# A hybrid decoder layer on one core: sigmoid gates on ScalarE, stores of one step moved, two orders of work changed, output projection in two pairs of banks

## The diff under test

There are five groups of edits. (1) The gate of `glu` is taken by one Sigmoid on ACT from the bank; before, ACT took Exp and DVE added one and took a reciprocal over 128x576. A one-element Exp on ACT stands before the softmax of steps 0 and 1, two taps of the convolution move from before step 0 into it and its neighbourhood, and two small loads are issued one tile earlier. (2) The six stores of step 4 stood between two loads of values; the four of keys and convolution states go behind the key loads of the same step, the two of values into step 5. (3) In the heads' steps a few instructions change places on DVE and ACT: the turn of key chunk 7, the reciprocal of the deviations, the exponentials of the fourth head, the sigmoids of the normalized convolution and their product. (4) The output projection alternates between two pairs of banks, the sample tile (t = 4) comes before the second half of tile 3, and the last step's output goes from its own bank straight into `mixT`. (5) The halves of the up projection are 256 and 320 tokens in place of 288 and 288, and four banks change places.

```diff
+        MIXED = [(0, 0), (0, 1), (1, 0), (1, 1), (2, 0), (2, 1), (3, 0), (4, 0), (4, 1), (3, 1)]
+        PLACE = (0, 1, 2, 4, 3)
+        FH = 256
...
                 load_v(8 * b + 5)
-                if b == 4:
+                load_v(8 * b + 6)
+                if b == 5:
                     sp.wait_ge(s["v2_home"], 4)
                     sp.wait_ge(s["vs_put"], 1)
                     sp.dma_start(rows("v_p"), vP[:, 0:4, :]).then_inc(s["stored_v"], 16)
-                    sp.dma_start(a["v_s"][0].rearrange("b t h d -> (b t) (h d)"), vP[0:TS, 4, :]).then_inc(s["stored_cv"], 16)
-                    sp.wait_ge(s["knat_put"], TT)
-                    sp.dma_start(rows("k_p"), kNat[:, :, :]).then_inc(s["stored_k"], 16)
-                    sp.dma_start(a["k_s"][0].rearrange("b t h d -> (b t) (h d)"), kNs[0:TS, :]).then_inc(s["stored_ks"], 16)
-                    sp.wait_ge(s["glun_put"], 2)
-                    sp.dma_start(a["cv_p"][0, 0], cvT[0][0:CW - 1, :]).then_inc(s["stored_cv"], 16)
-                    sp.dma_start(a["cv_s"][0][:, CW - 1 - NT:CW - 1, :], cvT[1][0:TS, :]).then_inc(s["stored_cv"], 16)
-                load_v(8 * b + 6)
+                    sp.dma_start(a["v_s"][0].rearrange("b t h d -> (b t) (h d)"), vP[0:TS, 4, :]).then_inc(s["stored_v"], 16)
                 if b < NB - 2:
                     load_k(8 * b + 17)
                     load_k(8 * b + 18)
...
+                if b == 4:
+                    sp.wait_ge(s["knat_put"], TT)
+                    sp.dma_start(rows("k_p"), kNat[:, :, :]).then_inc(s["stored_k"], 16)
+                    sp.dma_start(a["k_s"][0].rearrange("b t h d -> (b t) (h d)"), kNs[0:TS, :]).then_inc(s["stored_ks"], 16)
+                    sp.wait_ge(s["glun_put"], 2)
+                    sp.dma_start(a["cv_p"][0, 0], cvT[0][0:CW - 1, :]).then_inc(s["stored_cv"], 16)
+                    sp.dma_start(a["cv_s"][0][:, CW - 1 - NT:CW - 1, :], cvT[1][0:TS, :]).then_inc(s["stored_cv"], 16)
...
-        bank8 = [OB, SM, TB0, TB1, SC0, SC1, Z0, Z1]
+        bank8 = [OB, SM, TB0, TB1, Z0, Z1, SC0, SC1]
+        mix_banks = [(Z0, Z1), (SC0, SC1)]
...
             def turn_out(b):
                 pe.wait_ge(s["o_norm"], b + 1)
-                if b == NB - 1:
-                    pe.wait_ge(s["h2_raw"], 3)
-                pe.transpose(TB0[:, 0:P], oN[:, :], ident).then_inc(s["ot_done"], 1)
+                pe.transpose((SM if b == NB - 1 else TB0)[:, 0:P], oN[:, :], ident).then_inc(s["ot_done"], 1)
...
             def mix_half(t, nh, part):
                 m = tok(t)
-                if part == 0 and t:
-                    pe.wait_ge(s["t1_put"], 2 * (t - 1) + nh + 1)
+                bank = mix_banks[t % 2][nh]
+                if part == 0:
+                    if t == 1:
+                        pe.wait_ge(s["nb_ready"], 3 * NB)
+                        pe.wait_ge(s["s_put"], 4 * NB)
+                    elif t:
+                        pe.wait_ge(s["t1_put"], 2 * (t - 2) + nh + 1)
...
-                            ins = pe.matmul(Z[nh][64 * x:64 * x + 64, :], mixT[:, 4 * x + k, TP_:TOK],
...
+                            ins = pe.matmul(bank[64 * x:64 * x + 64, :], mixT[:, 4 * x + k, TP_:TOK],
...
-                    ins = pe.matmul(Z[nh][0:m, :], mixT[:, k, t * P:t * P + m],
+                    ins = pe.matmul(bank[0:m, :], mixT[:, k, t * P:t * P + m],
...
             def h2_tile(t):
                 m = tok(t)
-                pe.wait_ge(s["h2_ready"], t + 1)
+                pe.wait_ge(s["h2_ready"], PLACE[t] + 1)
...
             mix_half(3, 0, 0)
+            turn_out(NB - 1)
             mix_half(3, 0, 1)
-            turn_out(NB - 1)
+            h2_tile(2)
+            pe.wait_ge(s["mix_put"], 1)
+            pe.wait_ge(s["ot_put"], NB)
+            for n in range(4):
+                mix_half(4, n // 2, n % 2)
             mix_half(3, 1, 0)
             mix_half(3, 1, 1)
-            pe.wait_ge(s["ot_put"], NB)
-            h2_tile(2)
 
             def up_group(f, n):
                 half, u = n // 2, n % 2
+                cols = (slice(0, FH), slice(FH, TOK))[half]
                 if f >= 2:
                     pe.wait_ge(s["ux_put"], 4 * (f - 2) + n + 1)
+                elif f == 1 and half == 0:
+                    pe.wait_ge(s["m4_put"], u + 1)
+                elif f == 1:
+                    pe.wait_ge(s["t1_put"], 8 + u + 1)
                 for k in range(KC):
                     for j, (w, x) in enumerate(((wuhi[f % 2], h2hi), (wuhi[f % 2], h2lo), (wulo[f % 2], h2hi))):
-                        ins = pe.matmul(bank8[4 * (f % 2) + n][:, 0:HALF], w[:, k, u * P:(u + 1) * P],
-                                        x[:, k, half * HALF:(half + 1) * HALF], start=(k == 0 and j == 0),
+                        ins = pe.matmul(bank8[4 * (f % 2) + n][:, 0:cols.stop - cols.start], w[:, k, u * P:(u + 1) * P],
+                                        x[:, k, cols], start=(k == 0 and j == 0),
                                         stop=(k == KC - 1 and j == 2))
                 ins.then_inc(s["up_done"], 1)
 
-            pe.wait_ge(s["h2_put"], 6)
-            pe.wait_ge(s["den_inv"], NB)
+            pe.wait_ge(s["h2_put"], 4)
+            pe.wait_ge(s["ot_put"], NB)
             pe.wait_ge(s["wu_lo"], 1)
             up_group(0, 0)
             up_group(0, 1)
-            pe.wait_ge(s["mix_put"], 1)
-            for n in range(4):
-                mix_half(4, n // 2, n % 2)
-            h2_tile(3)
+            h2_tile(4)
             pe.wait_ge(s["wu_lo"], 2)
             up_group(1, 0)
+            h2_tile(3)
             up_group(1, 1)
-            h2_tile(4)
             pe.wait_ge(s["h2_put"], 2 * TT)
             for f in range(2):
                 up_group(f, 2)
@@ -978,7 +991,7 @@
...
+                    pe.wait_ge(s["ux_put"], 4 * FT_N - 1)
...
-                if t == 1:
+                if t == 0:
...
             def put_out(b):
                 act.wait_ge(s["ot_done"], b + 1)
-                act.activation(oT[:, b, :], TB0[:, 0:P], ACT.Copy).then_inc(s["ot_put"], 1)
+                if b < NB - 1:
+                    act.activation(oT[:, b, :], TB0[:, 0:P], ACT.Copy).then_inc(s["ot_put"], 1)
+                    return
+                for e in range(2):
+                    for x in range(2):
+                        row = slice(64 * e, 64 * e + 64)
+                        src = SM[row, 0:P].rearrange("p (g x h q) -> p g x h q", g=2, x=2, h=4)[:, :, x, 2 * x + e, :]
+                        dst = mixT[row, 0:HP, TP_ + b * NT:TOK].rearrange("p (g x) q -> p g x q", x=2)[:, :, x]
+                        ins = act.activation(dst, src, ACT.Copy)
+                ins.then_inc(s["ot_put"], 1)
 
             def gate_exp(i, half):
                 if i:
                     act.wait_ge(s["z1_put"], 2 * i)
                 act.wait_ge(s["z1_done"], 4 * i + half + 1)
-                act.activation(sig[:, half * HALF:(half + 1) * HALF], Z[half][:, 0:HALF], ACT.Exp,
-                               bias=nbg[:, i:i + 1], scale=-1.0).then_inc(s["g_exp"], 1)
+                act.activation(sig[:, half * HALF:(half + 1) * HALF], Z[half][:, 0:HALF], ACT.Sigmoid,
+                               bias=b_in[:, 16 + i:17 + i]).then_inc(s["g_exp"], 1)
...
-            taps(6)
+            taps(4)
             act.wait_ge(s["qk_done"], 1)
             act.activation(qkN[:, :], TB0[:, :], ACT.Copy).then_inc(s["qk_home"], 1)
...
             spread_q(1)
+            me.then(act.activation(small[:, 31:32], epsr, ACT.Exp))
             taps(3)
             exps(0)
...
                     taps(3)
+                elif b == 6:
+                    sigmoids()
                 put_scores(b + 1, 0)
...
-                    taps(7)
+                    taps(8)
                     put_scores(1, 3)
                     spread_q(2)
                     taps(3)
                     gate_exp(3, 0)
                     taps(3)
                     gate_exp(3, 1)
-                    taps(5)
+                    me.then(act.activation(small[:, 31:32], epsr, ACT.Exp))
+                    taps(6)
                     exps(1)
...
+                    p_exps(h + 3)
                     p_turned(h + 2)
-                    p_exps(h + 3)
...
                     p_turned(7)
-                    sigmoids()
                     put_scores(7, 1)
...
             h2_upper(0)
             mix_squares(2)
             row_root(2)
-            split_up(0)
             h2_upper(1)
             put_out(NB - 1)
+            split_up(0)
             h2_upper(2)
-
+            split_up(1)
+
+            mix_squares(4)
+            row_root(4)
             mix_squares(3)
             row_root(3)
-            split_up(1)
+            h2_upper(4)
             h2_upper(3)
-            mix_squares(4)
-            row_root(4)
-            h2_upper(4)
...
                     if half == 0:
-                        ins = act.activation(ux[:, f % 2, u, 2:2 + HALF], bk[:, 0:HALF], ACT.Copy)
```

(124 more changed lines are left out.)

## The program it belongs to

```python
h = _rmsnorm(x, g_pre_mix)
z = h @ w_in + b_in
q, k, v, cva, cvg = jnp.split(z, [D_ATTN, 2 * D_ATTN, 3 * D_ATTN, 3 * D_ATTN + D_CV], axis=-1)
...
attn = moba_fn(q, k, v)
glu = cva * jax.nn.sigmoid(cvg)
glu_ext = jnp.concatenate([cv_hist, glu], axis=1)
c = _causal_dwconv(glu_ext, w_cv_dw, b_cv_dw)
c = jax.nn.silu(_layernorm(c, g_cv_ln, b_cv_ln))
c = c @ w_cv_pw + b_cv_pw
mix = jnp.concatenate([attn, c], axis=-1) @ w_out
x = x + _rmsnorm(mix, g_post_mix)
h = _rmsnorm(x, g_pre_ffn)
u = h @ w_up
u_ext = jnp.concatenate([ffn_hist, u], axis=1)
u = _causal_dwconv(u_ext, w_ffn_dw, b_ffn_dw)
gate, val = jnp.split(u, 2, axis=-1)
f = (jax.nn.silu(gate) * val) @ w_down
x = x + _rmsnorm(f, g_post_ffn)
```

## Baseline

| what | before |
|---|---|
| device time, median of 3 runs | 1016.22 us (1012.92 to 1019.4) |
| profiled execution, its own time | 1014.6 us |
| profiled execution, span | 1012.8 us |
| PE busy | 926.6 us (91%) |
| DVE busy | 638.3 us (63%) |
| ACT busy | 443.6 us (44%) |
| POOL busy | 446.8 us (44%) |
| mean granted TensorE clock | 0.962 |

### Profiler output for the unedited kernel

The page is one execution under the profiler, slowest core; times in us unless marked ns, Lnnn a source line. Parts: engine busy times, 40 slices in busy tenths (PEclk is TensorE's granted clock), DMA queues, the critical chain, the costliest instruction groups (busy, mean ns, idle before and its releaser), DMA issues.

```text
span 1012.8 us, 19639 instructions
## 1 busy us (share of the span) xinstructions
PE 926.6 (91%) x7520; PEld 706.0 (70%) x7520; DVE 638.3 (63%) x949; ACT 443.6 (44%) x893; POOL 446.8 (44%) x401
## 2 busy tenths in 40 slices
PE   5897999999988688889898789999999999999996
PEld 4554765555555455555455589999999999788884
DVE  4668785655558539662226468888888889424225
ACT  4464777777766336432312233333333332234333
POOL 1333768686845134300003345555555554333441
PEclk9998999999999799799899989999999999999998
DMA  9995999999998968995943112222222221222222
GB/s 344 346 402 187 377 362 380 379 387 355 363 334 314 331 209 265 356 339 189 271 125 98 42 43 84 83 84 84 84 84 84 84 84 42 83 83 84 83 79 93
DMA packets 134599, 205.06 MB, mean 202 GB/s; under 512 B 10097, under 2 KB 55154, under 8 KB 134080
## 3 DMA queue, kind: packets, MB, share of 16 engines
q1 hardware_dynamic: 134027, 202.69, 57.8%
q10 hardware_dynamic: 479, 1.13, 0.3%
HBM read 198.46 MB, written 5.68 MB: 202 GB/s over the span
## 4 chain that ended last, share of the span: by engine, by line
PE 68%; ACT 8%; POOL 6%; DVE 6%; issue 4%; DMA 4%; SPq 4%; POOLq 0%; ACTq 0%; DVEq 0%
PE tp L924 7%; PE z L924 6%; PE sc L924 6%; PE z L779 6%; POOL conv L1912 4%; PE z L649 4%; PE ob L924 4%; PE sc L551 4%; PE sm L924 3%; PE ob L613 3%; PE tp L955 3%; PE z L955 3%; PE ob L955 3%; PE z L636 2%; PE z L761 2%
## 5 line engine op out<-in xcount | busy, mean ns | idle before, releaser
L1912 POOL TENSOR_TENSOR conv<-conv,prod 128x576 f32<-128x576 f32 x120 | 170.5, 1421 | 101.4 <-ACT prod L1156 86.1
L1502 DVE STREAM_TRANSPOSE kT<-kN 128x2048 f32<-128x2048 f32 x64 | 146.0, 2298 | 53.6 <-DMA kN<-in_cache_k 39.9
L1155 ACT ACTIVATE prod<-glu,consts 128x512 f32<-128x512 f32 x124 | 89.2, 719 | 54.0 <-POOL conv L1912 43.7
L1958 POOL TENSOR_TENSOR wulo<-wu,wuhi 128x2048 fp32r<-128x2048 f32 x22 | 102.5, 4661 | 12.8 <-ACT wuhi L1223 12.8
L1976 POOL TENSOR_TENSOR wdlo<-wd,wdhi 128x1024 fp32r<-128x1024 f32 x22 | 58.7, 2670 | 83.4 <-ACT wdhi L1429 83.4
L649 PE MATMUL z<-hT,wz 128*128 128x512 f32 x192 | 85.4, 598 | 0.0
L1842 DVE TENSOR_TENSOR cvo<-cvo,sg 128x576 f32<-128x576 f32 x22 | 85.0, 3861 | 0.0
L551 PE MATMUL sc<-kT,qS 128*32 128x256 f32 x1024 | 65.3, 399 | 11.2 <-DVE kT L1502 7.1
L613 PE MATMUL ob<-vN,pT 128*32 128x128 f32 x2048 | 72.4, 289 | 2.1 <-DMA vN<-in_cache_v 1.8
L613 PEld LDWEIGHTS ob<-vN,pT 128*32 128x32 f32 x2048 | 58.8, 141 | 20.9 <-issue 15.8
L1954 POOL TENSOR_TENSOR h2lo<-h2raw,h2hi 128x512 fp32r<-128x512 f32 (+1 forms) x10 | 11.4, 1164 | 135.2 <-ACT h2hi L1250 135.2
(11 more groups left out here) (325 smaller groups left out, 2467.9 us busy)
## 6 DMA issues: line engine op xcount, KB each, us to landing
kN<-in_cache_k SPq DMA_DIRECT2D x256, 256.0 KB, 4.9
vN<-in_cache_v SPq DMA_DIRECT2D x256, 256.0 KB, 4.3
wu<-in_w_up SPq DMA_DIRECT2D x44, 512.0 KB, 4.7
wd<-in_w_down SPq DMA_DIRECT2D x22, 512.0 KB, 3.8
wz<-in_w_z SPq DMA_DIRECT2D x20, 512.0 KB, 6.9
wo<-in_w_out SPq DMA_DIRECT2D x1, 4096.0 KB, 15.3
xA<-in_x_prompt SPq DMA_DIRECT2D x4, 512.0 KB, 6.6
wq<-in_w_qkv SPq DMA_DIRECT2D x1, 2048.0 KB, 14.6
```

Of the source, the lines that this page charges most:

```text
L1155: act.activation(dst[:, 0:TP_], glu[:, i, j:j + TP_], ACT.Copy, scale=w_cv[:, i, j:j + 1])
L1502: dve.transpose(kT[:, u % 4, :, :].rearrange("p c (i k) -> p i c k", i=4), kN[:, c % 3, :, :].rearrange("p i (c k) -> p i c k", k=32)).the ...
L1912: pool.tensor_tensor(conv[:, i, :], conv[:, i, :], prod[:, n % 2, :], ALU.add).then_inc(s["prod_used"], 1)
L1958: pool.tensor_tensor(wulo[f % 2][:, :, :], wu[f % 2][:, :, :, :].rearrange("p k u n -> p k (u n)"), wuhi[f % 2][:, :, :].bitcast(F32), ALU ...
```

## Measured

New time over old: 0.9685, so faster.

| | before | after |
|---|---|---|
| device time, median | 1014.57 us (1011.69 to 1019.4, 4 runs) | 987.48 us (980.58 to 989.33, 4 runs) |
| ratio to before | | 0.9685, 95% interval 0.9647 to 0.9723 |
| span of the profiled execution | 1012.8 us | 985.2 us |
| PE busy | 926.6 us (91%) | 922.8 us (94%) |
| DVE busy | 638.3 us (63%) | 619.7 us (63%) |

The change is faster: 27.1 us between the medians, 27.6 us between the two profiled spans, both a ratio of 0.973. The ratio in the table, 0.9685, says somewhat more, some 32 us (28 to 36 us by its interval), so the size is known to about 5 us only. PE's work is nearly the same (3.8 us less busy time), so the rest of the gain between the traces, 23.8 us, is time in which PE waited.

What follows compares the result with a forecast made beforehand. PE was taken as nearly full up to about 530 us, so its few waits count, with longer normalization waits around 540 to 620 us. Savings of 5 + 8 + 11 = 24 us gave 992 us, range 979 to 1007 us.

Steps and rivals of the forecast that it cites:

- the new order where the output projection ends and the up projection begins: Output projection and up projection's start: 11 of some 20 us of PE idle time and slow clock taken off.
- Gates and moved taps: Early steps: no DVE reciprocal and addition per gate, shorter PE waits before step 1 and for ACT's copy; 5 us off.
- the statement that nothing of it could be lost again: Whole kernel: PE and transfers have no later slack to lose the gain in, so all 24 us reach the end.
- Stores and heads' orders: Step 4: stores no longer ahead of an awaited key load, convolution product first; 8 us off.
- The way in which the prediction saw itself fail: Late stores hold step 5's output write, early sigmoids hold ACT in step 6: two 12 us stalls, about 1018 us.
- Unequal halves cost nothing, since the columns are as many: Up projection: splitting the tokens into unequal halves adds no time, the column count being the same.

## Review

### Why the prediction was right, and where its sizes were off

The kernel became 27 us faster by the medians (1014.57 to 987.48 us) and some 32 us by the estimated ratio (0.9685, interval 0.9647 to 0.9723). The prediction was 992 us, from 24 us in three terms.

**The main cause** is the new order where the output projection ends and the up projection begins. With the two pairs of banks, the earlier sample tile and the up halves of 256 and 320 tokens put alone into the kernel before, it took 1004.21 us against 1019.11 us, ratio 0.9852 (0.9831 to 0.9873): 14.9 us, about half of the whole. The stretch from the end of the last attention step to the fifth up pair went from 94.8 to 81.3 us, and it is 81.3 us in the full change too. Up to the third pair PE was idle for 12.85 of 67.54 us before and for 2.96 of 53.97 us after, and the granted clock rose from 0.92 to 1.00. The prediction named this mechanism: the samples' normalization under the second half of the prompt's last tile (tile 3), that tile's normalization under the up groups. It took 11 us for it, and that term was too small by 4 us. It counted PE's idle time and the clock as 20 us together (12.9 us idle and 6.8 us for the clock, the latter taken over the idle time too; over busy time alone the same clock gives 1.3 + 4.6 us) and guessed, without a reason for the share, that about half would go. Of the idle time 9.9 us went, and PE's busy time for the same products fell by another 3.7 us. The samples' rows were scaled 1.8 us after the second half of tile 3 had ended (542.9 and 541.1 us of the span), so the first up group covered the last part of their chain too.

About half of this cause is the place of the sample tile. With everything else of this part kept, but the samples' projection put back behind the first two up groups, the kernel took 1011.93 us (ratio 0.9923, 0.9889 to 0.9957, to a kernel before of 1020.67 us), and the stretch to the fifth pair 87.9 us, 6.6 us more than with the new place: PE waited 4.9 us for the samples' scaled rows and 2.0 us for their low parts, and the 48 products behind them took 9.16 us at a granted clock of 0.77, against 7.04 us at 1.00 later. The other half, 6.9 us, came with the second pair of banks, the transpose of tile 2 ahead of tile 3's second half, the last attention output's own bank, and the uneven halves (which bring 0.2 us here, as below). Before, PE stood 3.6 us for tile 2's low parts ahead of the first up group, since its transpose came only behind all of tile 3, and the first group took 4.97 us at a granted clock of 0.66; after, that wait is gone and the group takes 2.87 us, of which only 0.3 us less is due to its fewer columns (3.16 to 2.88 us in later pairs). How the first three share the half was only read from the traces: they were not tried one by one.

**Gates and moved taps**: 5 us predicted, for the reciprocal taken off DVE and two taps of the convolution put behind a copy that PE waits for. Alone they gave 4.5 us (ratio 0.9958, 0.993 to 0.9985, which is 1.5 to 7.1 us). The two waits that the prediction named shrank by 5.9 us together, from 3.8 and 2.8 us to none and 0.7 us. But the statement that nothing of it could be lost again did not hold: in the same stretch, up to 135 us of the span, PE's wait for turned keys grew from 1.9 us (0.5 to 2.3 us in all six kernels without this part) to 5.7 us, and to 5.9 us in the full change, with the key transfer behind it. Of PE's waits some 2 us are gone in net; the rest of the 4.5 us is not traced, and that the term came out so near is in part luck.

**Stores and heads' orders**: 8 us predicted, for the stores that stood in the transfer queue ahead of awaited key loads and for the product of the convolution taken first. The stores behind the key loads alone gave 5.4 us (0.9948, 0.9922 to 0.9973), the new orders of DVE and ACT alone 3.0 us (0.997, 0.9947 to 0.9993), together 8.4 us, each with some 2 to 3 us either way. With the stores moved, DVE's wait of 9.5 us for a key chunk in attention step 4 and PE's wait of 7.7 us behind it, for the first heads' output, are gone, and the step took 57.1 us in place of 66.4 us. With the orders, PE's wait of 3.3 us for the convolution's product is gone and step 6 is 5 to 6 us shorter, but two other waits of the heads' steps grew by 6.7 us in total, about 3 us of it in a place in step 5 where PE had not waited, so that PE's idle time in step 5 rose from 6.2 to 8.0 us. The way in which the prediction saw itself fail did not come. It had the moved stores hold the write of the second heads' output in step 5: DVE stood 10.9 us ahead of that write, 11.0 us before, and waited for PE's product both times. And it had the early sigmoids hold ACT in step 6: that step became shorter.

**Unequal halves cost nothing, since the columns are as many**: this step was wrong. The columns are as many, but the time is not: a double pair (twice 128 columns of the up projection) takes 25.60 us in place of 25.44 us, and from the fifth pair to the end the kernels with 256 and 320 take 386.2 to 386.3 us, those with 288 and 288 take 384.8 to 384.9 us (three traces and five). The split also brought next to nothing at the start, 54.0 us against 54.2 us up to the third pair. It costs 1.4 us behind the fifth pair in the change as it is. These are readings of traces; in the repeated times the kernel with equal halves (ratio 0.9879, 0.9806 to 0.9951) cannot be told from that with unequal ones (0.9852).

The four parts multiply to 0.973, with an uncertainty of about 0.005. The ratio of the two medians is 0.973 too, the estimated ratio is 0.9685 (0.9647 to 0.9723). The two agree within their uncertainties, so no effect between the parts is shown, but one of up to some 10 us is not excluded either.

PE's clock scatters too much to judge a single trace by its total: for the same products of one attention step PE was busy between 52.2 and 58.7 us in eight kernels, at granted clocks from 0.98 to 0.88. The comparisons above rest on repeated times, on waits, and on the stretch behind the attention steps, which repeats to 0.3 us.

### What to carry to other kernels

- Where one stage ends in a row-wise normalization that goes back and forth between engines, do the tile whose chain is longest before the last large block of products, and give the matmul engine a second set of banks so that it can. Here 13.5 us came from that, with not one product fewer; how much of it is the banks alone was not tried.
- A wait of the matmul engine can cost more than its length: here the products behind waits ran at a granted clock of 0.63 to 0.77, though not behind every wait (behind one of 2.2 us it was 0.63 in one kernel and 1.00 in another). Count both when an order is judged, and compare from event to event, not in fixed stretches.
- Stores that nobody awaits should not stand in a queue ahead of loads that somebody does; and work taken off an engine gains only up to the next wait behind it, often a transfer.

### What the runs showed of the hardware that was not expected

The time of a product by its columns: in the up projection, at a granted clock of 1.00, 24 products of 256 columns took 2.88 us (120.0 ns each), of 288 columns 3.16 us (131.7 ns; 133.3 ns in two of the three groups of 48, 6.40 us), and of 320 columns 3.52 us (146.7 ns, 48 in 7.04 us). From 288 to 256 columns 11.7 to 13.3 ns are won, from 288 to 320 columns 13.3 to 15.0 ns are lost; over the 192 products of a double pair the difference is 0.16 us.

A DVE instruction stopped for as long as GpSimd worked. The timeline of the kernel after (start us, us, instruction):

```profile
566.76 4.78 POOL L1979 TENSOR_TENSOR wulo<-wu,wuhi 128x2048 fp32r<-128x2048 f32 x1 [1.91 <-ACT wuhi L1245]
...
567.72 4.11 DVE L1853 TENSOR_SCALAR cvo<-ux,small 128x512 f32<-128x512 f32 x1 [0.60 <-ACT ux L1437]
```

The same DVE instruction took 0.55 us at 559.46 us, with no GpSimd work beside it. Here it took 4.11 us and ended at 571.83 us, 0.3 us behind the end of GpSimd's. "SBUF — State Buffer" in the Trainium skill, section "SBUF: two separate sides", says that DVE and GpSimd share a pair of ports under an exclusive lock: a DVE instruction in a 2-port mode, or with two inputs in SBUF beside a GpSimd instruction that reads SBUF, and a GpSimd instruction block each other, and whoever starts first has the pair for its whole instruction. The trace agrees in the time at which DVE comes free; in which mode the DVE instruction ran it does not show. In the up projection such times hide on DVE: its product with the gate (L1863 in the kernel after) took 4479 ns in the mean of 22 in the kernel after, 3861 ns before, and 2865 ns where the new output projection and up halves stood alone in the kernel before; that GpSimd is the reason for these differences was not tried. From the fifth pair to the end that kernel and the kernel after took the same time (386.3 us), so the longer DVE product did not reach the end.
